# Latent attention: the value products, the banks of the output rows, and one output block in another place

## What was changed

Three things in the even block. The values of token tiles 1 to 3 are all multiplied right behind the scores of head 0, and ScalarE copies them behind the exponentials of head 0 (before: one behind the scores of each of the heads 0 to 2, and copied ahead of the exponentials of that head). The eight output blocks take their banks from one list, 0, 2, 1, 6, 3, 4, 7, 5; before, the first four took 6, 0, 2, 1. The last four blocks no longer go through the general helper: block 4 is multiplied by the tiles of heads 0 to 5 ahead of the wait for head 7, and finished with the blocks 0 to 3. ScalarE and VectorE split the first half of `out_b` one head earlier.

```diff
-            of_s, of_t, of_o, of_v, of_rows = (0, 2, 1, 6), (3, 4), (7, 5), (3, 4, 5, 7), (6, 0, 2, 1)
+            of_s, of_t, of_o, of_v, of_rows = (0, 2, 1, 6), (3, 4), (7, 5), (3, 4, 5, 7), (0, 2, 1, 6, 3, 4, 7, 5)
...
                 for t in range(8):
                     scores(t)
-                    if t < 3:
-                        value(1 + t)
+                    if not t:
+                        for i in (1, 2, 3):
+                            value(i)
                     if t:
                         turn(t - 1, (0, 1))
...
-                name, parts, bn, blocks = o_b[0]
-                u = W.take(name, parts, bn)
+                units = [W.take(name, parts, bn) for name, parts, bn, _ in o_b]
+                blocks = [block for _, _, _, part in o_b for block in part]
...
+                            name = o_b[m // 4][0]
                             pe.wait_ge(W.ready(name), S.V.of("o", 2 * k + 1), ps.empty(*key_))
-                            i_ = mm3(pe, banks[m], u, k, c * P, c * P + P, oo[k], k == 0, k == 3)
+                            i_ = mm3(pe, banks[m], units[m // 4], k, c * P, c * P + P, oo[k], k == 0, k == 3)
...
                 output_of(7)
                 rows((2, 3), (2,))
-                rows((0, 1, 2, 3), (3,))
-                run(add_tensor(pe, S, o_b[1:], oo, [P] * 4, lambda k: S.V.of("o", 7)))
+                rows((4,), (0, 1, 2))
+                rows((0, 1, 2, 3, 4), (3,))
+                rows((5,), (0, 1, 2, 3))
+                rows((6,), (0, 1, 2, 3))
+                rows((7,), (0, 1, 2, 3))
... vector
-                    if t == 4:
+                    if t == 3:
                         W.rest(dve, ("uq", 1))
... scalar
-                    if t < 3:
-                        value(1 + t)
                     if t < 8:
                         exps(t)
+                    if not t:
+                        for i in (1, 2, 3):
+                            value(i)
...
-                    if t == 3:
+                    if t == 2:
                         W.round(act, ("uq", 1))
```

More of the change, by code:

```diff
@@ L3327, in rows @@
                                 banks.append(ps.take(*key_, of=of_rows))
+                            name = o_b[m // 4][0]
                             pe.wait_ge(W.ready(name), S.V.of("o", 2 * k + 1), ps.empty(*key_))
-                            i_ = mm3(pe, banks[m], u, k, c * P, c * P + P, oo[k], k == 0, k == 3)
+                            i_ = mm3(pe, banks[m], units[m // 4], k, c * P, c * P + P, oo[k], k == 0, k == 3)
                             if k == 3:
-                                i_.then_inc(*up(S.P, *key_, unit=name if m == 3 else None))
+                                i_.then_inc(*up(S.P, *key_, unit=name if m % 4 == 3 else None))
                 rows((0, 1), (0, 1))
```

## What the kernel has to compute

```python
def block_causal_attention(q, k, v):
    ...
        s = jnp.einsum('bqhd,bkhd->bhqk', q[:, start:end], k[:, :end]).astype(jnp.float32) * scale
        mask = chunk_id[None, :end] <= chunk_id[start:end, None]
        p = jax.nn.softmax(jnp.where(mask, s, -jnp.inf), axis=-1).astype(v.dtype)
        outs.append(jnp.einsum('bhqk,bkhd->bqhd', p, v[:, :end]))
    ...

def mla(c_q, c_kv, k_pe, q_a_norm, w_uq, kv_a_norm, w_ukv, q_norm, k_norm, pos):
    ...
    kv = (rmsnorm(c_kv, kv_a_norm) @ w_ukv).reshape(B, S, MLA_HEADS, MLA_NOPE + MLA_V)
    v = kv[..., MLA_NOPE:]
    ...
    o = block_causal_attention(q, k, v)
    return o.reshape(B, S, MLA_HEADS * MLA_V)

def even_mixer(...):
    ...
    return jnp.concatenate([a, b], axis=-1) @ w_out
```

## The kernel as it stood

| what | value |
|---|---|
| median of the runs | 3055.1 us |
| profiled execution, its own time | 3053.1 us |
| its span | 3051.3 us |
| TensorE (PE) busy | 2969.2 us, 97% |
| VectorE (DVE) busy | 1744.5 us, 57% |
| ScalarE (ACT) busy | 1274.9 us, 42% |
| share of PE in the chain that ended last | 87% |
| 16 DMA engines, mean | 89 GB/s read and written over the span |

### Profiler output for the unedited kernel

How to read it: one execution, slowest core, us unless ns; L and a number is a source line. 1 busy time by engine, 2 the same in 40 slices (tenths; PEclk the granted TensorE clock), 3 DMA queues, 4 the chain that set the end, 5 groups by cost and what they waited for, 6 DMA issues and landing times.

```text
span 3051.3 us, 41428 instructions
## 1 busy us (share of the span) xinstructions
PE 2969.2 (97%) x17664; PEld 2458.4 (81%) x17664; DVE 1744.5 (57%) x2135; ACT 1274.9 (42%) x1679; POOL 331.1 (11%) x301
## 2 busy tenths in 40 slices
PE   8999989999999999999999998999999999999999
PEld 5877778778888777778887875789988888788998
DVE  6445464556544776466444755666665554566665
ACT  5443443443322574343223546544444333344442
POOL 1010001010000111010001100132410000013340
PEclk9999999999999999999999999999999999999999
DMA  5341123223332322233332330233332222223331
GB/s 189 107 122 30 43 78 125 97 72 103 98 93 80 105 69 85 68 89 98 102 91 80 95 90 25 65 104 98 104 104 94 88 86 86 83 76 104 110 101 66
DMA packets 340104, 274.89 MB, mean 90 GB/s; under 512 B 28768, under 2 KB 308832, under 8 KB 339408
## 3 DMA queue, kind: packets, MB, share of 16 engines
q1 hardware_dynamic: 335552, 252.83, 28.0%
q0 software_dynamic: 4368, 19.41, 1.9%
HBM read 263.83 MB, written 8.39 MB: 89 GB/s over the span
## 4 chain that ended last, share of the span: by engine, by line
PE 87%; DVE 6%; ACT 4%; issue 2%; POOL 0%; DMA 0%; DVEq 0%; SPq 0%; ACTq 0%; POOLq 0%
PE ps L190 86%; ACT arena L204 2%; DVE arena L213 1%; ACT whi L207 1%; DVE arena L221 1%; DVE hT L213 1%; PE ps L193 1%; DVE wlo L213 1%; DVE xlo L221 0%; POOL arena L213 0%; ACT arena L207 0%; ACT L204 0%; ACT split L207 0%; DVE split L213 0%; DMA arena<-in_x 0%
## 5 line engine op out<-in xcount | busy, mean ns | idle before, releaser
L190 PE MATMUL ps<-split,whi 128*128 128x512 f32 (+1 forms) x3008 | 888.6, 373 | 18.6 <-DVE hT L213 13.1
L213 DVE TENSOR_TENSOR wlo<-wraw,whi 128x2048 fp32r<-128x2048 f32 (+5 forms) x261 | 566.4, 2173 | 474.1 <-ACT whi L207 473.7
L190 PE MATMUL ps<-xhi,whi 128*128 128x512 f32 (+2 forms) x2040 | 764.0, 380 | 19.0 <-DVE xlo L213 7.1
L190 PE MATMUL ps<-xhi,wlo 128*128 128x512 f32 (+2 forms) x1984 | 741.1, 374 | 0.0
L190 PE MATMUL ps<-xlo,whi 128*128 128x512 f32 (+2 forms) x1944 | 729.9, 376 | 0.0
L190 PEld LDWEIGHTS ps<-split,whi 128*128 128x128 f32 x3008 | 549.7, 189 | 134.0 <-issue 31.5
L207 ACT ACTIVATE whi<-wraw 128x2048 fp32r<-128x2048 f32 (+5 forms) x261 | 457.0, 1754 | 337.0 <-PE ps L190 236.5
L190 PE MATMUL ps<-split,wlo 128*128 128x512 f32 (+1 forms) x1504 | 554.4, 369 | 0.0
L190 PEld LDWEIGHTS ps<-xhi,whi 128*128 128x128 f32 (+1 forms) x2040 | 380.6, 188 | 104.6 <-issue 14.5
L190 PEld LDWEIGHTS ps<-xhi,wlo 128*128 128x128 f32 (+1 forms) x1984 | 373.7, 188 | 68.6 <-issue 4.8
L190 PEld LDWEIGHTS ps<-xlo,whi 128*128 128x128 f32 (+1 forms) x1944 | 365.7, 188 | 68.4
(11 more groups left out here) (137 smaller groups left out, 2406.4 us busy)
## 6 DMA issues: line engine op xcount, KB each, us to landing
wraw<-in_ffn_w_up SPq DMA_DIRECT2D x128, 512.0 KB, 5.3
wraw<-in_odd_w_in SPq DMA_DIRECT2D x24, 1024.0 KB, 5.1
wraw<-in_ffn_w_gate SPq DMA_DIRECT2D x44, 512.0 KB, 4.0
wraw<-in_ffn_w_down SPq DMA_DIRECT2D x20, 1024.0 KB, 5.1
wraw<-in_ffn_w_down SPq DMA_DIRECT2D x24, 768.0 KB, 4.4
wraw<-in_xattn_wkv SPq DMA_DIRECT2D x16, 1024.0 KB, 5.7
wraw<-in_xattn_wq SPq DMA_DIRECT2D x8, 1024.0 KB, 5.3
wraw<-in_xattn_wo SPq DMA_DIRECT2D x8, 1024.0 KB, 5.2
```

What stands on the lines that cost most here:

```text
L190: return self.e.matmul(out, lhsT, rhs, start=start, stop=stop, skip_group_check=True)
L213: return self.e.tensor_tensor(out, a, b, op)
```

## Measured

New time over old: 0.995, so faster.

The changed kernel takes 3039.97 us (median of 4 runs, 3037.91 to 3040.76) against 3054.11 us before (4 runs): a ratio of 0.995, 95% interval 0.9938 to 0.9962. That is 14.1 us or 0.46% faster, more than twice the forecast gain of 6.5 us and outside the forecast range.

A forecast was written before the change was run, and what follows sets the result against it. TensorE was taken to bound the stretch, broken by three long waits with slow matmuls behind each. Gains of 1.5, 3.0 and 2.0 us summed to 6.5 us, giving 3048.6 us, range 3043.5 to 3053.5.

The forecast's parts named there:

- The values: Scores of head 1, standing still 2.46 us: two value products fill the wait, counted as 1.5 us of gain.
- scores, maxima and exponentials then set the pace: Head 2's scores: they wait for head 1's exponentials, already by 0.20 us before, and the values ahead of them are gone.
- the slow matmuls behind the wait: TensorE behind each of three long waits: matmuls run slowly, twelve at 0.37 us each against 0.23 us at full clock.
- The banks of the first output rows: First output block: banks free earlier than bank 6 save 3.6 us, less 0.6 expected back: 3.0 us.
- a wait for head 5's result: Output rows: expected to wait for this result, giving back 0.6 us of the 3.6 us.
- Block 4 ahead of the wait for head 7: Wait of 2.06 us for head 7's result: nine matmuls (2.1 us) fill it; 2.0 us counted with slow matmuls behind.
- the next block: Adds ahead of the next block: VectorE has less time, but that block starts with its first tiles, so nothing charged.

## Review

### Why the gain was twice the forecast

Three of the four places were named rightly, one of them sized far too low; the fourth was not seen. The main cause of the gain is the first: the three value products, moved to where TensorE had stood still, are worth 5.6 us of the 14.1 us, where 1.5 us were forecast.

**The values (forecast 1.5 us, measured 5.6 to 6.5 us): the main cause.** With only the value products, their copies and the weight split put back, the changed kernel took 3045.53 us instead of 3039.97 us, and the attention stretch 6.45 us longer. The prediction saw that the scores of head 1 waited 2.46 us for head 0's exponentials and that two value products would fill this. It then took most of that back: head 2's scores would wait instead, because they already waited 0.20 us for head 1's exponentials and "scores, maxima and exponentials then set the pace". That step failed: the 0.20 us was read as the pace of the loop, when ScalarE itself was waiting for TensorE. With the values moved on TensorE alone, head 2's scores still waited 0.20 us and no more. ScalarE before (start, length, idle before); the first row is the copy of head 0's transposes and that of a value product, the second the exponentials of head 1:

```profile
1859.90 1.09 ACT L207 ACTIVATE arena<-ps 128x512 f32<-128x512 f32 x2 [4.10 <-PE ps L193]
1860.87 2.15 ACT L204 ACTIVATE arena<-ps,sml 128x128 f32<-128x128 f32 x4
```

VectorE before, the last step of head 1's maxima:

```profile
1858.39 0.16 DVE L221 SCALAR_TENSOR_TENSOR sml<-sml 128x4 f32<-128x4 f32 x1
```

The maxima were there at 1858.55 us. The exponentials began 2.3 us later, because in ScalarE's order these two copies stand ahead of them. It had been idle 4.10 us for the transposes, and on TensorE the transposes stood behind the scores that had waited 2.46 us and behind a value product whose matmuls were slow (0.83 granted in that window). With the values moved on TensorE alone, ScalarE's idle time there was 1.06 us. With the values out of the way the exponentials of head 1 began 3.7 us after the start of that head's scores (1856.78 to 1860.47 us), not 9.5 us (1851.35 to 1860.87 us), and head 2's scores met no wait. From the scores of head 0 to those of head 3 the time fell from 21.30 to 15.78 us: TensorE's idle time by 3.1 us, and its busy time by 2.4 us, with a granted clock of 1.00 in place of 0.92. So the 1.5 us left out the slow matmuls behind the wait as well, which the prediction had named; the clock fell behind this wait of 2.46 us in all three traces that have it. Moving the values on TensorE alone gave 4.4 of the 6.45 us; the order on ScalarE gave 1.1 us more up to head 3's scores, and the last 0.9 us belong to that order or to the earlier weight split.

**The banks of the first output rows (forecast 3.0 us, measured 2.1 to 3.6 us): right.** With the old four banks back the wait of 2.19 us returned; the kernel was 2.1 us slower by the runs and its stretch 3.55 us longer. The prediction had summed 3.6 us for the wait and the slow matmuls behind it and taken 0.6 us off for a wait for head 5's result; that wait did not come, only one of 0.18 us for ScalarE.

**Block 4 ahead of the wait for head 7 (forecast 2.0 us, measured 1.3 to 2.1 us net): right in kind, the size uncertain.** With block 4 back behind the blocks 0 to 3, the wait of 2.05 us and the low clock behind it returned, 2.9 us by the trace, of which the next block gave 0.85 us back; the runs show 1.3 us and overlap. For the next block the prediction had charged nothing: with all parts in, the next block waits 0.54 us for its first weights and 0.52 us for its sums.

**The shift of the bank rotation (not in the sum, measured about 2.9 us).** The prediction followed the diff inside the block it touches. But the removed call to the general helper also drew four banks from a rotation that all later blocks share. With that shift alone, set into the kernel before ahead of the last retention head, a wait of 5.35 us for VectorE's add became shorter ones, 2.9 us by the medians (3051.98 against 3054.86 us, an interval that just reaches no change). From an early wait of the retention block to the output, that run is 4.0 us shorter than the kernel before, and the changed kernel 2.75 us. The two have the same four waits there; behind the last of them several of the changed kernel's matmuls took 0.43 us each, and that run's 0.23 us. The Trainium skill, "Perfetto Trace Analysis", section "Matmuls" under "Optimizing Tensor Performance", advises that independent groups of matmuls rotate through different PSUM banks so that emptying one overlaps the next group's work. The trace agrees, and adds that rotating is not enough: the same eight banks in the same order, started four further on, cost or saved these microseconds, and putting the old start back under the new list cost 9.1 us.

The undoings of the values, the banks and block 4 add up to 12.9 of the 13.35 us of the attention stretch by the traces; that they fit so closely is in part luck, since one stretch can be 2 us off by the clock alone (below). By the medians they and the shift alone come to 11.9 of 14.1 us. The remaining 2.2 us stay open: the scatter of the runs is as large (2 to 6 us from the lowest to the highest of one kernel), and the parts may act together.

### What to carry to other kernels

Before a wait is called the pace of a loop, follow the waiter's releaser one step further: here ScalarE, the releaser, was itself idle 4.10 us for transposes that stood behind movable work on TensorE. Work that nobody needs soon, as these values, belongs where the pipeline is still empty. Price a wait together with the matmuls behind it: of the 13.35 us of the attention stretch 6.0 us were slow matmuls and not idle time. And a change that takes or leaves buffers of a shared rotation moves every later user: list the bank and its last user for each block behind it, and look there for a wait on the emptying of a bank.

### What was not expected of the hardware

A wait of about 2 us does not have a fixed price. In the kernel before and in the kernel before with only the bank rotation shifted ahead of the last retention head, the attention block is the same code, and TensorE has the same waits of 2.19 us (ahead of the first output rows) and 2.06 us (for head 7). In the first, the granted clock of the windows behind both is 0.83, a mix of 2.4 and 1.2 GHz, and the matmuls took up to 0.43 us each; in the second it stayed at 2.4 GHz behind both. Kernel before, behind the 2.06 us:

```profile
1920.00:1930.00 10.00, 9.94 (x37) 7.67 (x36) 6.07 (x7) 6.76 (x9) 3.87 (x3) 0.83 0.00 1
```

Kernel before with the shift, the window behind the same wait, and the rows behind both waits:

```profile
1922.00:1932.00 10.00, 8.88 (x39) 7.02 (x38) 7.07 (x8) 6.79 (x9) 3.86 (x3) 1.00 0.00 1
```

```profile
1905.41 0.47 PE L190 MATMUL ps<-split,whi 128*128 128x512 f32 x1 [2.19 <-ACT arena L204]
...
1908.26 1.04 PE L193 MATMUL ps<-ident,arena 128*128 128x128 f32 x8
...
1921.39 0.50 PE L190 MATMUL ps<-split,whi 128*128 128x512 f32 x1 [2.06 <-DVE split L213]
...
1928.27 0.50 PE L190 MATMUL ps<-split,whi 128*128 128x512 f32 x1 [1.12 <-DVE hT L213]
```

The twelve matmuls behind the 2.19 us took 2.85 us here and 4.42 us in the kernel before. Behind the 2.06 us the higher clock gained only 0.55 us up to the next block (15.17 against 15.72 us), because TensorE then ran into a wait of 1.12 us for the bank of block 4, which the trace of the kernel before does not show. The whole stretch was 2.2 us shorter (85.41 against 87.61 us). So a stage of one trace can be 2 us off by the clock alone, which bounds every stretch compared here. Whole runs scatter with it too: of the 11 runs with the shift alone, the one of 3049.97 us had a mean granted clock of 0.996, and the one of 3056.41 us 0.993.
